# A causal convolution of width 31: one channel tile moved from ScalarE and GpSimd to TensorE, as diagonal matmuls

### What is the reference?

```python
cond = silu(c) @ ada_w + ada_b                    # modulation: six rows of 1024
h = modulate(rmsnorm(x, norm1_g), shift1, scale1)
z = h @ w_in + b_in                               # 1024 -> 2048
u, v, val, gate = split(z)                        # 512 channels each
y_a = spatial_gating_mixer(gelu(u), gelu(v), ...) # layernorm of v, 128x128 mixing, times u
# conformer_conv_mixer(val, gate, ...):
y = val * sigmoid(gate)
y = conv_general_dilated(y, conv_w[:, None, :], padding=[(30, 0)],
                         feature_group_count=512) + conv_b      # depthwise, 31 taps
y_b = silu(layernorm over groups of 64 channels(y))
x = x + gate1 * (concatenate([rmsnorm(y_a), rmsnorm(y_b)]) @ w_out)
```

### What does the change do?

Tile 3 becomes 31 matmuls accumulated in one PSUM tile: ScalarE writes, for each tap, a 128x128 diagonal matrix of its weights (`ident` times the tap's column) into one of eight buffers, and TensorE multiplies it with the shifted input. The matmuls stand in groups of five between the units of the projection. ScalarE adds the bias while copying the sum out. VectorE takes tile 2 whole and accumulates in SBUF instead of PSUM. GpSimd's additions are gone. The order of loads changes (one `ada` tile ahead of `in_w1`, `out1` to `out3` ahead of the last four of `ada` 2), and some splits stand at other places in the queues of ScalarE and VectorE.

```diff
--- before.py
+++ after.py
@@ -270,12 +270,7 @@
         V = Zf[:, 1024:2048].rearrange("p (t n) -> p t n", t=2)
         SQY, GQ = tiles(Zf[:, 0:1024], 4), tiles(Zf[:, 1024:2048], 4)
         CV, SG = YT[:, 0:4, :], YT[:, 4:8, :]
-        PW = 256 + P
-        PB = [v[:, o:o + PW] for v, o in ((flat2(YT[:, 4:8, :]), 0), (flat2(YT[:, 4:8, :]), PW), (flat2(QT[:, :, :]), P),
-                                          (flat2(QT[:, :, :]), P + PW), (flat2(KM[:, :, :]), 0), (flat2(KM[:, :, :]), PW))]
-        CVG = flat2(CV)[:, 1024 - PW:1024]
-        TAPPED = (256, 256, 256 - P)
-        CVP = (ps[2][:, 0:256], ps[2][:, 256:512], ps[3][:, 0:256 - P])
+        DM = tiles(flat2(YT[:, 4:8, :]), 8)
         YC = flat2(SR1[:, :, :])[:, 0:4 * 286].rearrange("p (c n) -> p c n", c=4)
         RTS, RGS = [st[:, 28 + 2 * i:30 + 2 * i] for i in range(5)], st[:, 40:56]
         blk = flat2(QT[:, :, :])[:, 0:P]
@@ -371,7 +366,7 @@
 
         s_rp, s_rc = sem("s_rp"), sem("s_rc")
 
-        s_glu, s_sg, s_yc, s_tap, s_dm, s_dp = (sem(n) for n in ("s_glu", "s_sg", "s_yc", "s_tap", "s_dm", "s_dp"))
+        s_glu, s_sg, s_yc, s_tap, s_dm, s_dp, s_cv3 = (sem(n) for n in ("s_glu", "s_sg", "s_yc", "s_tap", "s_dm", "s_dp", "s_cv3"))
         s_wtp, s_wt, s_e = (sem(n) for n in ("s_wtp", "s_wt", "s_e"))
         s_uv, s_tn, s_mn, s_mtp, s_mh, s_ml = (sem(n) for n in ("s_uv", "s_tn", "s_mn", "s_mtp", "s_mh", "s_ml"))
         s_mxp, s_mx, s_my, s_vm, s_ks = (sem(n) for n in ("s_mxp", "s_mx", "s_my", "s_vm", "s_ks"))
@@ -518,15 +513,16 @@
             rows128("in_u1", w_in, 512, 512, 4, 4)
             ada(A["ada_w"], 1, (2, 3), 2048)
             rows128("in_w0", w_in, 0, 512, 0, 4)
+            ada(A["ada_w"], 1, (4,), 2048)
             rows128("in_w1", w_in, 0, 512, 4, 4)
-            ada(A["ada_w"], 1, (4, 5, 6, 7), 2048)
+            ada(A["ada_w"], 1, (5, 6, 7), 2048)
             rows128("out0", w_out, 0, D, 0, 2)
             ada(A["ada_w"], 2, (0, 1, 2, 3), 4096)
             W.together([7, 4, 5, 0, 1, 2, 3])
-            ada(A["ada_w"], 2, (4, 5, 6, 7), 4096)
             for h in range(1, 4):
                 rows128(f"out{h}", w_out, 0, D, 2 * h, 2)
-            W.together([7, 4, 5, 0, 6, 1, 2, 3])
+            ada(A["ada_w"], 2, (4, 5, 6, 7), 4096)
+            W.together([0, 1, 2, 3, 6, 7, 4, 5])
             ada(A["ada_f_w"], 3, range(5), 0)
             for i in range(NPAIR):
                 if i == 0:
@@ -662,13 +658,6 @@
             po.memset(blk[0:64, :][:, 0:64], 1.0 / 64).then_inc(s_set, 1)
             po.memset(blk[64:128, :][:, 64:128], 1.0 / 64).then_inc(s_set, 1)
 
-            po.wait_ge(s_set, BLK)
-            for j in range(1, TAPS):
-                po.wait_ge(s_dm, j + 1)
-                if j > 1:
-                    po.wait_ge(s_dp, j - 1)
-                po.tensor_tensor(CVG, CVG, PB[j % len(PB)], ALU.add).then_inc(s_dp, 1)
-
             po.wait_ge(s_mxp, 2)
             const(rope[:, 0, :, :], A["cos"].rearrange("(t p) d -> p t d", p=P), s_c3)
             const(rope[:, 1, :, :], A["sin"].rearrange("(t p) d -> p t d", p=P), s_c3)
@@ -848,49 +837,44 @@
 
             iu, iw = S.first["in_u0"], S.first["in_w0"]
 
-            def products(lo, hi):
-
-                for j in range(lo, min(hi, TAPS)):
-                    if j > len(PB):
-                        ac.wait_ge(s_dp, j - len(PB))
-                    dst = PB[j % len(PB)] if j else CVG
-                    for ct, x, n in ((2, 256 - P, P), (3, 0, 256)):
-                        o = dst[:, 0:P] if ct == 2 else dst[:, P:PW]
-                        if j:
-                            ins = act(o, YC[:, ct, x + j:x + j + n], ACT.Copy, scale=cw[:, ct, j:j + 1])
-                        else:
-                            ins = act(o, YC[:, ct, x:x + n], ACT.Identity, scale=cw[:, ct, 0:1], bias=C1[:, CB + ct:CB + ct + 1])
-                    ins.then_inc(s_dm, 1)
+            def diagonals(i):
+
+                for j in range(5 * i, min(5 * i + 5, TAPS)):
+                    if j >= 8:
+                        ac.wait_ge(s_dp, j - 7)
+                    act(DM[:, j % 8, :], ident[:, :], ACT.Copy, scale=cw[:, 3, j:j + 1]).then_inc(s_dm, 1)
 
             hi_to(iu + AHEAD)
             ac.wait_ge(s_rc, 3)
             ac.wait_ge(s_yc, 4)
-            products(0, 6)
+            diagonals(0)
             hi_to(iu + 1 + AHEAD)
             hi_to(iu + 2 + AHEAD)
-            products(6, 11)
+            diagonals(1)
             hi_to(iu + 3 + AHEAD)
-            products(11, 16)
+            diagonals(2)
             ac.wait_ge(s_t0, T0["u1"])
             act(V[:, 0, :], ps[4][:, :], ACT.Gelu).then_inc(s_uv, 1)
             ac.wait_ge(s_un, S.end["in_u1"])
             act(V[:, 1, :], ps[5][:, :], ACT.Gelu).then_inc(s_uv, 1)
             hi_to(iw + AHEAD)
-            products(16, 20)
+            diagonals(3)
 
             ac.wait_ge(s_tn, 4)
             act(st[:, 24:26], st[:, 21:24:2], ACT.Sqrt, bias=eps[:, 0:1]).then_inc(s_tn, 1)
             hi_to(iw + 1 + AHEAD)
-            products(20, 24)
+            diagonals(4)
             hi_to(iw + 2 + AHEAD)
-            products(24, 28)
-            hi_to(iw + 5)
-            products(28, 31)
+            diagonals(5)
+            hi_to(iw + 3 + AHEAD)
+            diagonals(6)
             ac.wait_ge(s_un, S.end["in_w1"])
             for ct in range(4):
                 act(U[:, ct, :], ps[ct // 2][:, 256 * (ct % 2):256 * (ct % 2) + 256], ACT.Gelu,
                     bias=C1[:, BU + ct:BU + ct + 1]).then_inc(s_uv, 1)
             warm(ACT.Sqrt)
+            ac.wait_ge(s_dp, TAPS)
+            act(CV[:, 3, :], ps[3][:, 0:256], ACT.Identity, bias=C1[:, CB + 3:CB + 4]).then_inc(s_cv3, 1)
 
             io = S.first["out0"]
             for h in range(2):
@@ -905,10 +889,11 @@
             for k in range(4):
                 ac.wait_ge(s_yt, k + 1)
                 act(AH[:, k, :], YA[:, k, :], ACT.Copy).then_inc(s_ah, 1)
+            for i in (0, 1):
+                hi_to(io + i + AHEAD)
             rooted(RGS, ps[3][:, 0:16], SUM_G)
             warm(ACT.Silu)
-            for i in (0, 1, 2):
-                hi_to(io + i + AHEAD)
+            hi_to(io + 2 + AHEAD)
             for h in range(2):
                 ac.wait_ge(s_gn, h + 3)
                 for ct in (2 * h, 2 * h + 1):
@@ -1372,15 +1357,13 @@
 
                 for j in range(lo, min(hi, TAPS)):
                     for ct in range(3):
-                        n = TAPPED[ct]
-                        src = YC[:, ct, j:j + n]
+                        src = YC[:, ct, j:j + 256]
                         if j == 0:
-                            ve.wait_ge(s_yc, 4)
-                            ts(CVP[ct], src, cw[:, ct, 0:1], C1[:, CB + ct:CB + ct + 1], ALU.mult, ALU.add).then_inc(s_tap, 1)
+                            ve.wait_ge(s_yc, ct + 1)
+                            ts(CV[:, ct, :], src, cw[:, ct, 0:1], C1[:, CB + ct:CB + ct + 1], ALU.mult, ALU.add).then_inc(s_tap, 1)
                         else:
                             ve.wait_ge(s_tap, 3 * (j - 1) + ct + 1)
-                            stt(CVP[ct] if j < TAPS - 1 else CV[:, ct, 0:n], src, cw[:, ct, j:j + 1], CVP[ct], ALU.mult,
-                                ALU.add).then_inc(s_tap, 1)
+                            stt(CV[:, ct, :], src, cw[:, ct, j:j + 1], CV[:, ct, :], ALU.mult, ALU.add).then_inc(s_tap, 1)
 
             iu, iw = S.first["in_u0"], S.first["in_w0"]
             taps(0, 2)
@@ -1421,7 +1404,7 @@
             taps(20, 22)
             lo_to(iw + 2 + AHEAD)
             taps(22, 26)
-            lo_to(iw + 5)
+            lo_to(iw + 3 + AHEAD)
             taps(26, 29)
 
             io = S.first["out0"]
@@ -2221,11 +2204,20 @@
             ins.then_inc(s_wtp, 1)
 
 
+            def diagonals(i):
+
+                for j in range(5 * i, min(5 * i + 5, TAPS)):
+                    te.wait_ge(s_dm, j + 1)
+                    mm(ps[3][:, 0:256], DM[:, j % 8, :], YC[:, 3, j:j + 256],
+                       start=(j == 0), stop=(j == TAPS - 1)).then_inc(s_dp, 1)
+
             def between_v(i):
                 if i == 0:
                     te.wait_ge(s_col, 2)
                 for k in ((0, 1), (2, 3), (4, 5), (6, 7))[i]:
                     ada(1, k)
+                if i:
+                    diagonals(i - 1)
 
             te.wait_ge(W.sems[BROW], 16)
             strip(("in_u0", "in_u1"), (4, 5), OP_X, 0, brow_v, between_v, per=2)
@@ -2233,6 +2225,7 @@
             def between_u(i):
                 if i == 0:
                     columns(2, 7)
+                diagonals(3 + i)
 
             te.wait_ge(s_yc, 4)
             by_channel(("in_w0", "in_w1"), lambda ct: tile_of((0, 1), ct), "u", (0, 2), between_u)
@@ -2257,7 +2250,7 @@
                 added_up(7, SQY[:, k, :], k, 4)
             te.wait_ge(s_set, BLK)
             te.wait_ge(s_tap, 3 * TAPS)
-            te.wait_ge(s_dp, TAPS - 1)
+            te.wait_ge(s_cv3, 1)
             for h in range(2):
```

### Where does the old version spend its time?

One profiled execution on the slowest core, in us unless ns is written; L12 is line 12 of the kernel. 1 busy time (PEld: TensorE's weight loads), 2 busy tenths in 40 slices (PEclk: granted clock), 3 DMA queues, 4 the chain that ended last, 5 costly groups with the idle time before them and its releaser, 6 DMA issues.

```text
span 737.8 us, 12950 instructions
## 1 busy us (share of the span) xinstructions
PE 677.4 (92%) x5315; PEld 532.3 (72%) x5316; DVE 356.9 (48%) x718; ACT 334.7 (45%) x715; POOL 105.0 (14%) x106
## 2 busy tenths in 40 slices
PE   5989987999999999999999899997999998968796
PEld 4678565979999999999878778776766555434352
DVE  4547995657544445445778896434511111101111
ACT  6346883547333333344679896675411111101011
POOL 0401882020000002000200045550000000000000
PEclk9998998999999999999999999999999999989899
DMA  9998998658666455544654356659979999999996
GB/s 338 381 367 333 353 383 288 246 197 316 228 229 230 171 175 189 201 175 137 228 185 141 129 180 186 227 195 401 364 302 423 418 422 418 422 421 420 421 406 214
DMA packets 76706, 211.42 MB, mean 287 GB/s; under 512 B 7463, under 2 KB 34245, under 8 KB 62822
## 3 DMA queue, kind: packets, MB, share of 16 engines
q1 hardware_dynamic: 75602, 209.91, 75.8%
q0 software_dynamic: 800, 0.63, 0.5%
q10 hardware_dynamic: 244, 0.03, 0.0%
HBM read 209.51 MB, written 1.05 MB: 285 GB/s over the span
## 4 chain that ended last, share of the span: by engine, by line
PE 64%; DVE 12%; DMA 10%; ACT 5%; SPq 5%; issue 2%; POOL 1%; ACTq 0%; DVEq 0%; POOLq 0%
PE ps L2005 9%; PE ps L2006 9%; PE ps L2007 9%; PE ps L2725 6%; PE ps L2018 5%; SPq L467 4%; PE ps L2019 4%; PE ps L2020 4%; DVE ps L1382 4%; DMA ring<-in_expert_w_up_dram 4%; DMA ring<-in_expert_w_gate_dram 4%; DVE ring_low L1255 3%; PE ps L2690 3%; PE ps L2767 2%; PE ps L2736 2%
## 5 line engine op out<-in xcount | busy, mean ns | idle before, releaser
L1255 DVE TENSOR_TENSOR ring_low<-ring,HI 128x1024 fp32r<-128x1024 f32 (+1 forms) x119 | 140.7, 1227 | 18.7 <-ACT HI L740 18.7
L740 ACT ACTIVATE HI<-ring 128x1024 fp32r<-128x1024 f32 (+1 forms) x135 | 133.3, 1053 | 19.8 <-DMA ring<-in_w_in_dram 17.7
L2005 PE MATMUL ps<-AH,HI 128*128 128x256 f32 (+1 forms) x328 | 92.5, 282 | 1.0 <-DVE Z L1521 0.6
L2006 PE MATMUL ps<-AL,HI 128*128 128x256 f32 (+1 forms) x328 | 91.8, 280 | 0.0
L2007 PE MATMUL ps<-AH,ring_low 128*128 128x256 f32 (+1 forms) x328 | 91.8, 280 | 0.0
L2725 PE MATMUL ps<-ring,ZM 128*32 128x256 f32 x880 | 67.9, 406 | 14.0 <-DMA ring<-in_expert_w_up_dram 10.5
L2005 PE MATMUL ps<-HI,AH 128*128 128x512 f32 x160 | 65.7, 411 | 1.7 <-DVE AH L1773 0.6
L2005 PEld LDWEIGHTS ps<-AH,HI 128*128 128x128 f32 (+1 forms) x328 | 61.2, 187 | 3.9 <-issue 3.2
L2006 PE MATMUL ps<-ring_low,AH 128*128 128x512 f32 x160 | 63.6, 397 | 0.0
L2006 PEld LDWEIGHTS ps<-AL,HI 128*128 128x128 f32 (+1 forms) x328 | 61.4, 187 | 0.0
L2007 PEld LDWEIGHTS ps<-AH,ring_low 128*128 128x128 f32 (+1 forms) x328 | 61.3, 187 | 0.0
(11 more groups left out here) (399 smaller groups left out, 1284.5 us busy)
## 6 DMA issues: line engine op xcount, KB each, us to landing
ring<-in_expert_w_up_dram SPq DMA_DIRECT2D x28, 1024.0 KB, 23.0
ring<-in_expert_w_gate_dram SPq DMA_DIRECT2D x27, 1024.0 KB, 26.2
ring<-in_expert_w_down_dram SPq DMA_DIRECT2D x24, 1024.0 KB, 22.2
ring<-in_w_ffn_in_dram SPq DMA_DIRECT2D x20, 1024.0 KB, 6.4
ring<-in_w_in_dram SPq DMA_DIRECT2D x18, 1024.0 KB, 5.6
ring<-in_ada_w_dram SPq DMA_DIRECT2D x16, 1024.0 KB, 11.0
ring<-in_w_ffn_out_dram SPq DMA_DIRECT2D x11, 1024.0 KB, 7.2
ring<-in_ada_w_dram SPq DMA_DIRECT2D x16, 512.0 KB, 11.9
```

Source lines behind the costliest of these rows:

```text
L740: act(HI[:, (i + 1) % UNITS, 0:w], W.view(name)[:, o:o + w], ACT.Copy).then_inc(s_hi, 1)
L1255: tt(W.low(name)[:, o:o + w], W.view(name)[:, o:o + w], HI[:, (i + 1) % UNITS, 0:w].bitcast(F32), ALU.subtract).then_inc(s_lo, 1)
L2005: mm(dst, lh, rh, start=start, stop=False)
L2006: mm(dst, lh, rl, start=False, stop=False)
```

### What were the times without the change?

| what | value |
|---|---|
| time, median of 3 | 738.67 us (738.57 to 739.69) |
| profiled execution | 739.69 us, its span 737.8 us, mean granted clock 0.979 |
| TensorE busy (PE) | 677.4 us, 92% of the span |
| VectorE busy (DVE) | 356.9 us, 48% |
| ScalarE busy (ACT) | 334.7 us, 45% |
| GpSimd busy (POOL) | 105.0 us, 14% |
| chain that ended last | PE 64%, DVE 12%, DMA 10%, ACT 5% |
| its line L1382 (taps on VectorE) | 4% |
| HBM read | 209.51 MB |

### What was expected?

TensorE and VectorE were taken to bound the kernel in turn. 13.3 us added, 6.3 of idle and about 3 of low clock won back: 3.4 us later, less perhaps half a microsecond; 741.8 us, range 739.2 to 744.6.

### Faster or slower?

The kernel now needs 1.1% more time.

The changed kernel takes 746.0 us (median of 4 runs, 745.43 to 747.97), the kernel before beside it 739.18 us. The ratio is 1.0107, with a 95% interval from 1.0072 to 1.0143: slower by about 7 us, where 3 were forecast. All 23 recorded executions of the changed kernel lie between 744.98 and 755.95 us, with a median of 747.13. The profiled execution took 747.3 us, its span is 745.5 us.

A forecast was written before the change was run, and what follows sets the result against it.

The forecast's parts named there:

- the convolution's own cost: Fourth channel tile's convolution on TensorE: 13.3 us added, 6.3 idle and about 3 low clock won back, so 3.4 us later.
- the new load order may return half a microsecond: Behind the stage, to the kernel's end: the changed order of weight loads may give back half a microsecond.
- TensorE's 13 us would mostly be absorbed: Ahead of the mixing matmuls: 31 matmuls of about 0.43 us add 13.3 us, largely offset by idle time and low clock.
- about 1 us of earlier waits filled: TensorE ahead of the mixing matmuls: added matmuls fill about 1 us of waits, so the mixing matmuls start at 115.5.
- 6.3 of idle time: TensorE ahead of the first half's squares: its 6.28 us idle, waiting for VectorE's queue, is won back.
- about 3 of low clock won back: Sums of squares and group means on TensorE: at full clock they take 1.8 and about 1.7 us, regaining about 3.
- VectorE's added taps would be hidden: VectorE takes over half a tile: 31 x 0.13 = 4.0 us more, less than TensorE's addition.
- the stage ends at 124.7 us: End of the group means: 124.7 us against 121.33 in the kernel before, 3.4 us later.
- the delay reaches the end: Behind the stage TensorE is nearly always busy (19.47 of 20 us in 140 to 160), so the 3.4 us delay persists.

### Why the direction was right and the size wrong

The prediction was 741.8 us, slower by about 3 us, in a range up to 744.6; measured were 746.0 us against 739.18. The direction was right, and the forecast of the convolution's own cost nearly came out (3.4 us forecast, 2.4 measured with the loads put back); one term of the sum, the order of the loads, had the wrong sign and ten times its size.

**The main cause** of the 7 us, 5.2 of them, is the new order of weight loads, in which `out1` to `out3` stand ahead of the last four modulation tiles, together with a TensorE that no longer idles between the first four modulation tiles and the last four. The three loads take the buffers that come free early. The four tiles are left with the buffers of the first four, which TensorE frees only behind the whole projection: they are asked for together from 114.64 us on, where before they were asked for one by one from 90.49 to 106.22. TensorE gets to them before they have landed, stands still three times (0.20, 1.46 and 0.55 us) and then works at half clock (0.50 granted in 128 to 132 us). The stretch from the modulation tile behind the group means to the spread of the group scales takes 12.47 us instead of 7.29. With the old order of loads, buffers and splits and the new convolution the kernel took 741.9 us, ratio 1.0032, and the stretch 7.29 us; with the order of loads and buffers left new and only the places of the splits put back it took 746.67 us, and the stretch 13.96. With 24 of the 31 diagonal matmuls left out, and the new order of loads, the stretch was 7.28 us too: each half of the cause is harmless in this stretch without the other.

**The step that failed** is "the new load order may return half a microsecond". It cost 5.2 us. I read the change of order for what it brings forward (`out1` to `out3`, split earlier) and not for the buffers that it takes from the tiles behind, and I took from the kernel before that the modulation tiles are there in time, when both the moment of asking and the moment of need were to move: the idle time that the forecast counted as won back was also the time in which those tiles could have landed.

**That TensorE's 13 us would mostly be absorbed** was right. The forecast was 13.3 us added, about 1 us of earlier waits filled, 6.3 of idle time and about 3 of low clock won back. These rounded terms leave 3.0; the moments at which the forecast had the group means end gave 3.4. Five diagonal matmuls took 78.69 - 76.61 = 2.08 us to the next instruction, so 31 take 12.9 us. With the loads put back the trace shows the rest: no idle time ahead of the sums of squares (6.28 before), none of the waits of 0.61 and 0.98 us in the projection, and 3.70 us for sums and group means that took 6.32 (121.33 - 115.01). 12.9 - 6.28 - 1.59 - 2.62 = 2.4 us, and that kernel was slower than the one before by 0.32% (0.05 to 0.59%), or 2.4 us.

**That VectorE's added taps would be hidden** was right, but closely: forecast were 4.0 us more, the trace shows 4.6, and one split of 1.2 us besides, which I had left out. In the changed kernel the sums of squares did wait 0.78 us for VectorE's queue; in the kernel with the loads put back, which has not got that split, they waited for nothing. With tile 2's taps narrowed as well as the loads put back the time stayed at 741.86 us, so VectorE did not set it there. With most of the diagonal matmuls left out instead, VectorE did set it: the kernel took 744.45 us, some 1.6 us less for 10 us of work and the stall removed, and by the intervals not clearly less.

**That the stage ends at 124.7 us** (the stage runs from the projection to the end of the group means) missed in the changed kernel's trace: it ended at 121.6. That trace has none of the half-clock stretches that the trace of before has at 52 and 69 us, and it is 3.0 us ahead by the first pair of modulation tiles, before a single diagonal matmul; without that lead the end would be 124.6. With the loads put back the stage ended at 122.3, with a lead of 1.6 us. Positions in one profiled execution carry that much chance; lengths of a stretch, like the 7.28 or 7.29 us in five kernels, don't.

**That the delay reaches the end** held as far as 413 us: a split on VectorE starts at 170.4 us against 164.9 in the kernel before, and one far behind it at 418.6 against 413.1, 5.5 us later both times.

**What stays open.** By the traces the stage costs 3.2 us and the stretch behind it 5.2, together 8.4, against 6.8 by medians and 7.9 by the ratio. The two traced spans differ by 7.7 us: 8.4, less the lead of 3.0, plus 2.2 that the changed kernel's trace loses between 413 us and the end. The one with the loads put back loses 1.3 there. Both have a stretch of lower clock near 415 us (0.85 in 410 to 420 in the changed kernel against 1.00 before), which some other kernels' traces have not got; no run tied it to the change. The new order of loads cost about 3 us with the old convolution too (742.04 us, ratio 1.0042), ahead of the sums: the weights of the projection's last part stand behind a waiting modulation tile in the queue and are asked for at 74.18 us instead of 65.54, VectorE waits 1.31 us that it did not wait before, and it has one split of 1.2 us more. How much each is worth, and how much of it is still in the changed kernel, I did not split up.

### What carries over to other kernels?

An order of loads and the buffers that they take are one schedule: before moving a load ahead of others in an in-order queue, find out which buffer is then left for each load behind it, which instruction frees that buffer, and when, with the new work counted in. Work put into an engine's idle time costs what it exceeds that time by, less the clock it saves; but it also moves every release that the engine gives, and takes away the time in which transfers landed unseen. Removing work from one of two engines that end a stage together gained next to nothing here.

### What did the hardware show that was not expected?

Filling TensorE's idle time was worth 2.5 us of clock: the sums of squares and the group means took 6.18 us behind an idle of 6.25 us and 3.70 us where diagonal matmuls had filled it. The Trainium skill, "TensorE: Matmul & The Clock Gate", section "What's actually happening", says that the default state is throttled and activity releases the throttle. The trace agrees with that: 0.50 was granted in 120 to 124 us behind the idle time, 1.00 in 118 to 122 us where it was filled.

Short waits went with a fall of the clock as well. In the changed kernel no idle time between 125 and 132 us is longer than 1.46 us, and the clock was at half from 126.9 us on, for 6.8 us; in the kernel with only the splits put back, where the longest wait was 2.29 us, it was at half from 127.9 us, for 10.2 us. The same matmuls without waits between them (121.33 to 127.4 us before) kept 1.00 in 124 to 128 us. So 2.2 us of waiting cost 5.2.
